# Band attention computed for pairs of heads that share a value tile, with one PSUM bank per half of the queries

### What does this kernel compute?

```python
def chunk_band_attention(q, k, v, rel_table):
    ...
    kb = jnp.concatenate([kp[:, j:j + nc] for j in range(LEFT_CHUNKS + 1)], axis=2)
    vb = jnp.concatenate([vp[:, j:j + nc] for j in range(LEFT_CHUNKS + 1)], axis=2)
    scores = jnp.einsum('bcqhd,bckhd->bhcqk', q, kb).astype(jnp.float32) * (HEAD_DIM ** -0.5)
    qi = jnp.arange(CHUNK)[:, None]
    km = jnp.arange(BAND)[None, :]
    dist = LEFT_CHUNKS * CHUNK + qi - km
    idx = jnp.clip(dist, -(CHUNK - 1), MAX_REL) + (CHUNK - 1)
    bias = rel_table[:, idx].astype(jnp.float32)
    ...
    scores = scores + bias[None, :, None]
    scores = jnp.where(valid[None, None, :, None, :], scores, NEG_INF)
    p = jax.nn.softmax(scores, axis=-1).astype(v.dtype)
    o = jnp.einsum('bhcqk,bckhd->bcqhd', p, vb)
    return o.reshape(bsz, s, D_ATTN)
```

### What was edited?

The order of units is now pair, half, head of the pair. The cut probabilities of both heads of a pair for one half of the queries lie side by side (the halo queries belong to the first half), and one product serves both heads; the first half goes to PSUM bank 6 and the second to bank 7. What is evicted is 64 rows of 130 or 128 columns for each head. The cut position tables have four slots in place of two and are cut earlier by GpSimd. In the second half the mask row is no longer added over the last 256 keys.

```diff
@@ -111,7 +111,7 @@
 LAST_G = max(i for i, (kind, _) in enumerate(CHUNKS) if kind == "g")
 
 
-ATT = [("halo", 0)] + [(h, i) for h in range(HEADS) for i in range(2)]
+ATT = [("halo", 0)] + [(2 * p + odd, i) for p in range(HEADS // 2) for i in range(2) for odd in range(2)]
 NU = len(ATT)
 TURN_LAG = 2
 S0 = P
@@ -126,14 +126,14 @@
 
 def attend_at(u):
 
-    h, half = divmod(u - 6, 2)
-    return (h, half) if 0 <= h < HEADS else None
+    n, half = divmod(u - 6, 2)
+    return (n, half) if 0 <= n < HEADS else None
 
 
 def out_at(u):
 
-    h, odd = divmod(u - 7, 2)
-    return h if not odd and 0 <= h < HEADS else None
+    n, odd = divmod(u - 7, 2)
+    return n if not odd and 0 <= n < HEADS else None
 
 
 
@@ -254,12 +254,15 @@
     near_a = m.at(R_LRU + 32768, "near_a", [4, NEAR])
     near_b = m.at(R_GW + 4736, "near_b", [3, NEAR])
     near_c = m.at(R_LRU + 30336, "near_c", [NEAR])
-    near_hi = m.at(R_Z + ZP * 4 + 2 * HEADS * Q * 4, "near_hi", [2, NEAR], F32R)
-    near_lo = m.at(R_Z + ZP * 4 + 2 * HEADS * Q * 4 + 2 * NEAR * 4, "near_lo", [2, NEAR], F32R)
+    near_at = [R_Z + ZP * 4 + 2 * HEADS * Q * 4 + 2 * NEAR * 4 * i for i in range(2)] + [
+        R_HT + 51328 + 2 * NEAR * 4 * i for i in range(2)]
+    near_hi = [m.at(o, f"near_hi{i}", [NEAR], F32R) for i, o in enumerate(near_at)]
+    near_lo = [m.at(o + NEAR * 4, f"near_lo{i}", [NEAR], F32R) for i, o in enumerate(near_at)]
     near = [near_a[:, h, :] for h in range(4)] + [near_b[:, h, :] for h in range(3)] + [near_c[:, :]]
-    PTB = (KT * Q * 4 + 31) // 32 * 32
-    pT_hi = [m.at(o, f"probsT_hi{i}", [KT, Q], F32R) for i, o in enumerate((R_LRU, R_HT + 41088))]
-    pT_lo = [m.at(o + PTB, f"probsT_lo{i}", [KT, Q], F32R) for i, o in enumerate((R_LRU, R_HT + 41088))]
+
+    PT = [(R_LRU, 6, HALO + P), (R_HT + 41088, 5, P)]
+    pT_hi = [m.at(o, f"probsT_hi{i}", [n, 2, q], F32R) for i, (o, n, q) in enumerate(PT)]
+    pT_lo = [m.at(o + n * 2 * q * 4, f"probsT_lo{i}", [n, 2, q], F32R) for i, (o, n, q) in enumerate(PT)]
     probs = m.at(R_LRU + 14464, "probs", [3, WIN])
     y_hi = m.at(R_HT + 24576, "y_hi", [KD, Q], F32R)
     y_lo = m.at(R_HT + 24576 + KD * Q * 4, "y_lo", [KD, Q], F32R)
@@ -319,6 +322,21 @@
 
     def cols_of(at, name, i):
         return cols[at, COLS[name] + i:COLS[name] + i + 1]
+
+    def probs_at(pT, u):
+
+        h, i = ATT[u]
+        return pT[i][:, 1:6, h % 2, HALO:HALO + P] if i == 0 else pT[i][:, :, h % 2, :]
+
+    def out_cols(i):
+
+        return (slice(0, HALO + P), slice(HALO + P, Q))[i]
+
+    def out_part(n, odd):
+
+        i = n % 2
+        w = (HALO + P, P)[i]
+        return bank(6 + i)[rows_of(odd), w * odd:w * odd + w]
 
     def halo_at(h):
         return slice(HB * h + HQ - HALO, HB * h + HQ)
@@ -720,17 +738,17 @@
 
             def split_near(h):
 
-                if h < 2:
+                if h < 4:
                     pool.wait_ge(y_lru_lo, 1)
                 else:
-                    pool.wait_ge(scored, 2 * h - 1)
+                    pool.wait_ge(scored, ATT.index((h - 4, 1)) + 1)
                 if h == 0:
                     pool.wait_ge(near_ready, 3)
                 if h == HEADS - 1:
                     pool.wait_ge(near_ready, 4)
-                own.did(g.tensor_copy(near_hi[:, h % 2, :], near[h]))
+                own.did(g.tensor_copy(near_hi[h % 4][:, :], near[h]))
                 own.wait()
-                g.tensor_tensor(out=near_lo[:, h % 2, :], in0=near[h], in1=f32(near_hi[:, h % 2, :]),
+                g.tensor_tensor(out=near_lo[h % 4][:, :], in0=near[h], in1=f32(near_hi[h % 4][:, :]),
                                 op=ALU.subtract).then_inc(near_split, 1)
 
             def norm_probs(u):
@@ -747,21 +765,22 @@
                     norm_probs(u - 1)
                 if u == 6:
                     tables((7,), near_c_in, 16)
-                h, odd = divmod(u + 1, 2)
-                if not odd and 2 <= h < HEADS:
-                    split_near(h)
+                if u % 4 in (1, 2) and u < 2 * HEADS - 4:
+                    split_near(2 * (u // 4 + 1) + u % 4 - 1)
                 for j in OUT_JOBS_AT.get(u, ()):
                     if j in POOL_JOBS:
                         weights_lo(j)
-                if 3 <= u <= 2 * HEADS + 1 and u % 2 == 1:
-                    h = (u - 3) // 2
-                    if h == 0:
+                if 4 <= u <= 2 * HEADS and u % 4 == 0:
+                    p = u // 4 - 1
+                    if p == 0:
                         pool.wait_ge(split_lo, 1)
-                    if h >= 2:
-                        pool.wait_ge(attended, h - 1)
-                    cols_h = slice(HALO * h, HALO * h + HALO)
-                    g.tensor_copy(pT_hi[h % 2][:, 0:5, 0:HALO], hp_hi[:, :, cols_h]).then_inc(halo_copied, 1)
-                    g.tensor_copy(pT_lo[h % 2][:, 0:5, 0:HALO], hp_lo[:, :, cols_h]).then_inc(halo_copied, 1)
+                    else:
+                        pool.wait_ge(attended, 2 * p - 1)
+                    cols_p = slice(2 * HALO * p, 2 * HALO * p + 2 * HALO)
+                    for dst, src in ((pT_hi[0], hp_hi), (pT_lo[0], hp_lo)):
+                        g.tensor_copy(dst[:, 0:5, :, 0:HALO],
+                                      src[:, :, cols_p].rearrange("p j (h q) -> p j h q", h=2)
+                                      ).then_inc(halo_copied, 1)
 
             for i in range(3):
                 pool.wait_ge(var1, i + 1)
@@ -974,22 +993,22 @@
                     return
                 h, i = ATT[u]
                 if h >= 2:
-                    act.wait_ge(attended, h - 1)
-                nc.scalar.activation(pT_hi[h % 2][:, 1 + i:6 + i, HALO + P * i:HALO + P * (i + 1)],
-                                     pair[2][:, 0:WIN].rearrange("p (j q) -> p j q", j=5), ACT.Copy
-                                     ).then_inc(split_hi, 1)
+                    act.wait_ge(attended, 2 * (h // 2 - 1) + i + 1)
+                nc.scalar.activation(probs_at(pT_hi, u), pair[2][:, 0:WIN].rearrange("p (j q) -> p j q", j=5),
+                                     ACT.Copy).then_inc(split_hi, 1)
 
             for u in range(ATT_STEPS + 1):
                 if 0 <= u - TURN_LAG < NU:
                     split_high(u - TURN_LAG)
                 if u < NU:
                     exponent(u)
-                if (h := out_at(u)) is not None:
-                    rows_h = slice(HD * (h % 2), HD * (h % 2) + HD)
-                    act.wait_ge(attended, h + 1)
-                    nc.scalar.activation(y_hi[rows_h, h // 2, :], bank(6 + h % 2)[rows_h, 0:Q], ACT.Identity,
-                                         bias=cols[rows_h, COLS["b_in"] + 2 * NA + h // 2:
-                                                   COLS["b_in"] + 2 * NA + h // 2 + 1]).then_inc(out_hi, 1)
+                if (n := out_at(u)) is not None:
+                    p, i = divmod(n, 2)
+                    act.wait_ge(attended, n + 1)
+                    for odd in range(2):
+                        step = nc.scalar.activation(y_hi[rows_of(odd), p, out_cols(i)], out_part(n, odd),
+                                                    ACT.Identity, bias=cols_of(rows_of(odd), "b_in", 2 * NA + p))
+                    step.then_inc(out_hi, 1)
                 for j in OUT_JOBS_AT.get(u, ()):
                     weights_hi(j)
             for f in range(3):
@@ -1322,9 +1341,7 @@
                 if u == 0:
                     dst, hi = hp_lo[:, :, :], hp_hi[:, :, :]
                 else:
-                    h, i = ATT[u]
-                    at = (slice(None), slice(1 + i, 6 + i), slice(HALO + P * i, HALO + P * (i + 1)))
-                    dst, hi = pT_lo[h % 2][at], pT_hi[h % 2][at]
+                    dst, hi = probs_at(pT_lo, u), probs_at(pT_hi, u)
                 n = 5 * HQ if u == 0 else WIN
                 v.tensor_tensor(out=dst, in0=pair[2][:, 0:n].rearrange("p (j q) -> p j q", j=5), in1=f32(hi),
                                 op=ALU.subtract).then_inc(split_lo, 1)
@@ -1338,14 +1355,15 @@
                     weights_lo(j)
                 if 0 <= u - TURN_LAG < NU:
                     split_low(u - TURN_LAG)
-                if (h := out_at(u)) is not None:
-                    rows_h = slice(HD * (h % 2), HD * (h % 2) + HD)
-                    dve.wait_ge(out_hi, h + 1)
-                    v.scalar_tensor_tensor(y_lo[rows_h, h // 2, :], bank(6 + h % 2)[rows_h, 0:Q],
-                                           cols[rows_h, COLS["b_in"] + 2 * NA + h // 2:
-                                                COLS["b_in"] + 2 * NA + h // 2 + 1],
-                                           f32(y_hi[rows_h, h // 2, :]), ALU.add, ALU.subtract
-                                           ).then_inc(out_lo, 1)
+                if (n := out_at(u)) is not None:
+                    p, i = divmod(n, 2)
+                    dve.wait_ge(out_hi, n + 1)
+                    for odd in range(2):
+                        at = rows_of(odd)
```

(40 more changed lines are left out.)

### What did one profiled run look like?

How to read it: one execution, slowest core, us unless ns; L and a number is a source line. 1 busy time by engine, 2 the same in 40 slices (tenths; PEclk the granted TensorE clock), 3 DMA queues, 4 the chain that set the end, 5 groups by cost and what they waited for, 6 DMA issues and landing times.

```text
span 570.9 us, 8624 instructions; the slowest of 8 cores (562.7 to 570.9 us)
## 1 busy us (share of the span) xinstructions
PE 520.6 (91%) x3175; PEld 471.7 (83%) x3175; DVE 424.6 (74%) x689; ACT 318.7 (56%) x495; POOL 208.6 (37%) x316
## 2 busy tenths in 40 slices
PE   1777999996999999999799899699999999999994
PEld 1666987786878899888699888599999999999993
DVE  5787899988676779811677545669888888888866
ACT  3577989986485577312576530064656546546520
POOL 1342647759261801930564311002331232232212
PEclk9787999998999999999999889989999999999998
DMA  7823080000002345140031181255666555555401
GB/s 220 251 91 111 1 271 25 1 1 2 1 1 84 130 123 174 43 142 9 7 106 38 49 247 36 86 182 188 204 204 214 187 185 185 184 185 185 148 2 73
DMA packets 18656, 65.30 MB, mean 114 GB/s; under 512 B 2211, under 2 KB 2739, under 8 KB 18614
## 3 DMA queue, kind: packets, MB, share of 16 engines
q1 hardware_dynamic: 18614, 64.75, 35.2%
HBM read 63.69 MB, written 1.05 MB: 113 GB/s over the span
## 4 chain that ended last, share of the span: by engine, by line
PE 68%; DVE 11%; ACT 8%; issue 5%; POOL 4%; DMA 3%; DVEq 0%; SPq 0%; POOLq 0%; ACTq 0%
PE pair L197 19%; PE pair L198 19%; PE pair L199 19%; PE pair L1665 5%; DMA raw<-in_weights 2%; PE pair L1608 2%; POOL state L642 1%; PE pair L1618 1%; DVE pair L1099 1%; ACT hT_hi L811 1%; ACT z L868 1%; DMA z<-in_x 1%; ACT pair L832 1%; POOL xc_lo L633 1%; PE pair L1475 1%
## 5 line engine op out<-in xcount | busy, mean ns | idle before, releaser
L197 PE MATMUL pair<-h1T_hi,ffn_hi 128*128 128x258 f32 x352 | 100.9, 287 | 0.5 <-DVE h1T_lo L1361 0.5
L198 PE MATMUL pair<-h1T_lo,ffn_hi 128*128 128x258 f32 x352 | 100.4, 285 | 0.0
L199 PE MATMUL pair<-h1T_hi,ffn_lo 128*128 128x258 f32 x352 | 100.3, 285 | 0.0
L802 ACT ACTIVATE ffn_hi<-raw 128x1024 fp32r<-128x1024 f32 x66 | 69.6, 1058 | 50.8 <-PE pair L199 30.3
L775 POOL TENSOR_SCALAR up<-up,cols 128x2 f32<-128x2 f32 x44 | 46.8, 1065 | 136.8 <-ACT up L1019 136.8
L1048 DVE TENSOR_TENSOR ffn_lo<-raw,ffn_hi 128x1024 fp32r<-128x1024 f32 x66 | 80.4, 1221 | 13.5 <-ACT ffn_hi L802 13.5
L197 PEld LDWEIGHTS pair<-h1T_hi,ffn_hi 128*128 128x128 f32 x352 | 67.4, 192 | 1.4 <-DVE h1T_lo L1361 0.6
L198 PEld LDWEIGHTS pair<-h1T_lo,ffn_hi 128*128 128x128 f32 x352 | 67.7, 192 | 0.8
L199 PEld LDWEIGHTS pair<-h1T_hi,ffn_lo 128*128 128x128 f32 x352 | 67.4, 191 | 0.0
L197 PE MATMUL pair<-hT_hi,wxl_hi 128*128 128x384 f32 (+2 forms) x160 | 59.4, 371 | 6.1 <-DVE xc L1099 2.4
L198 PE MATMUL pair<-hT_lo,wxl_hi 128*128 128x384 f32 (+2 forms) x160 | 58.5, 366 | 0.0
(11 more groups left out here) (229 smaller groups left out, 1356.9 us busy)
## 6 DMA issues: line engine op xcount, KB each, us to landing
raw<-in_weights SPq DMA_DIRECT2D x95, 512.0 KB, 4.3
z<-in_x SPq DMA_DIRECT2D x16, 512.0 KB, 7.9
gain<-in_ln_g SPq DMA_DIRECT2D x2, 512.0 KB, 5.8
shift<-in_ln_b SPq DMA_DIRECT2D x2, 512.0 KB, 6.6
gain<-in_ln_in_g SPq DMA_DIRECT2D x1, 512.0 KB, 10.0
shift<-in_ln_in_b SPq DMA_DIRECT2D x1, 512.0 KB, 11.7
b_out<-in_b_out SPq DMA_DIRECT2D x1, 512.0 KB, 4.9
near_a<-in_near SPq DMA_DIRECT2D x1, 512.0 KB, 4.8
```

Source lines behind the costliest of these rows:

```text
L197: pe.matmul(out, w_hi, x_hi, start=start, stop=False)
L198: pe.matmul(out, w_hi, x_lo, start=False, stop=False)
L199: return pe.matmul(out, w_lo, x_hi, start=False, stop=stop)
L802: nc.scalar.activation(hi, raw[:, j % RAW_SLOTS, :], ACT.Copy, scale=weight_scale(j)).then_inc(w_hi_done, 1)
```

### What were the times without the change?

| | |
|---|---|
| time, median of 3 runs | 571.42 us (569.37 to 573.54) |
| profiled execution: its time, span of the slowest core | 572.71 us, 570.9 us |
| TensorE busy | 520.6 us (91%), 3175 matmuls |
| VectorE, ScalarE, GpSimd busy | 424.6, 318.7, 208.6 us (74%, 56%, 37%) |
| attention on TensorE, first scores to last product by values | 269.0 to 329.3 us |
| steps of the pipeline, 284.67 to 317.23 us, by the starts of the transposes | 11 steps, 2.96 us each |
| five transposes in the chain of waits | 0.55 to 0.75 us |
| eviction of a head's result, 64x258: ScalarE, VectorE | 0.47, 0.49 us |
| cut of a w_out slice, 128x1024: ScalarE, VectorE | 1.06, 1.25 us |

### What was predicted before the run?

It took TensorE to bound the kernel where the change acts; -5.0 us for 44 matmuls, -0.6 at the end's lower clock and +1.0 for evictions made -4.6 us, so 566.8 us, 8 times in 10 between 562.5 and 571.0.

### What happened to the run time?

The kernel needs nearly the same time, 0.34% less.

The changed kernel takes 569.53 us (median), the kernel before 571.60 us in the same measurement: ratio 0.9966, 95% interval 0.9952 to 0.9980, so 2.0 us (1.1 to 2.7) faster. The time lies in the stated range, but 4.6 us of gain were forecast.

What follows compares the result with a forecast made beforehand.

Steps and rivals of the forecast that it cites:

- TensorE's saving: Attention stage: 36 fewer products and 8 fewer mask products, all 44 on TensorE's path, save 5.0 us.
- the price of a matmul: On TensorE, a narrow product costs nearly a full one: 0.112 us each for 36 products, 0.117 for 8 mask products.
- hidden except where w_out cuts share the step: Eight output evictions, each split in two: 0.2 us more on ScalarE and VectorE, hidden except there and at the end; costs about 1 us.
- The loop's floor of 2.3 us per step: Transposes, ScalarE's 0.71 and VectorE's 0.84 us before the next transposes: about 2.3 us, under TensorE's 2.65 per unit after.
- GpSimd's tables: GpSimd's earlier cuts of the position tables fit into its idle time; no gain or cost was counted.
- 0.6 us more for six matmuls at half clock at the end: Last part, overlapped by nothing, at granted clock near 0.51: its 6 missing matmuls save about 0.6 us more.
- the rival it named, half clock inside the steady part: TensorE, waiting in short gaps, gets half clock in attention; ten such microseconds add about 5 us, giving 574 us; no chance given.

### Why was the prediction wrong about the size?

**The main cause.** Merging the two heads does save TensorE's time, but the doubled evictions lengthened a loop that then set the pace. With the change, the loop transposes, hi cut, exponential, two evictions on ScalarE, two on VectorE, reciprocal, maximum, w_out cut where there is one, lo cut, next transposes but one took 6.68 us per two steps (5.56 without a w_out cut). With one eviction on each engine in place of two (the odd head's own result left out) the kernel took 565.97 us in place of 569.53, and the ten steady steps 27.17 us in place of 30.03 (from transposes 5 to 15, where a group of five transposes is one step's and the groups are numbered from 0). With all the work kept and only reordered (the lo evictions a step later on VectorE, ScalarE's w_out cuts of two steps ahead of its evictions) it took 565.93 us and the ten steps 26.3 us. Before the change they took 29.11. So at full clock the attention stage became 0.3 us shorter with the change, and 4.0 us shorter once the queues were reordered.

**TensorE's saving (5.0 us, all 44 missing matmuls on its path): right in kind, too large.** TensorE was busy for 31.99 of 32.56 us in the steady steps before (columns: us, busy time of PE, PEld, DVE, ACT and POOL with the number of instructions, granted clock, DMA share, GB/s):

```profile
284.67:317.23 32.56, 31.99 (x259) 31.77 (x260) 23.73 (x40) 21.32 (x41) 17.88 (x35) 1.00 0.20 66
```

Where it sets the pace the price of a matmul holds: between transposes 4 and 5 four are gone and 0.41 us with them. But eight of the 44 lie where another wait sets the distance. Two are gone between transposes 0 and 2, which took 4.20 us before and 4.22 after; six are gone between 14 and 15, which took 2.45 us before and 2.46 with the two queues reordered. So about 0.9 us of the 5.0 could not be saved. With the two queues reordered the attention stage took 54.4 us in place of 58.4. These 4.0 us also contain what the longer loop cost before in the steady steps (moving the lo evictions alone took 0.7 us out of them there).

**The evictions "hidden except where w_out cuts share the step", at about 1 us: this is the step that failed.** The size of the instructions was nearly right: half the width took 0.36 and 0.35 us in place of 0.47 and 0.48, which makes 0.25 and 0.22 us more for each eviction on ScalarE and VectorE, against 0.2 estimated. But they weren't hidden. Doing them twice cost 2.9 us of the ten steady steps and 0.5 us behind them, as the kernel with one eviction in place of two shows. The same splitting in the kernel before cost 0.55 us in these steps, in the two pairs with a w_out cut alone, as its other pairs stood at TensorE's 5.75 us.

**The loop's floor of 2.3 us per step: a wrong loop.** The prediction took transposes, hi cut and lo cut, and compared its 2.3 us with 2.65 us of TensorE work. This loop exists, and sets steps of 2.45 to 2.49 us in all the kernels. But the queues are in order: the exponential and the evictions stand behind the hi cut on ScalarE, and reciprocal, maximum and lo cut behind the evictions on VectorE. That closes a longer loop over two steps. It could be read in the kernel before: two pairs of steps took 6.04 and 6.35 us where the others took 5.75, and in the second of them the chain of waits already ran through exponential, eviction on ScalarE, eviction on VectorE, reciprocal, maximum, w_out cut and lo cut:

```profile
296.44 0.75 PE pair L1618 x5
...
297.82 0.88 ACT probs L965 x2
298.73 0.48 ACT y_hi L990
299.23 0.49 DVE y_lo L1344
...
300.77 1.13 DVE wo_lo L1048
301.90 0.75 DVE probsT_lo L1329
...
302.79 0.74 PE pair L1618 x5
```

**A cost the prediction hadn't counted: where an eviction's rows begin.** In the kernel before, the timeline of VectorE after an eviction of rows 0 to 63 and after one of rows 64 to 127:

```profile
293.05 0.48 DVE L1344 SCALAR_TENSOR_TENSOR y_lo<-pair,cols,y_hi 64x258 fp32r<-64x258 f32 x1 [0.30 <-ACT y_hi L990]
293.45 0.14 DVE L1318 RECIPROCAL inv_total<-total 128x1 f32<-128x1 f32 x1
293.52 0.80 DVE L1312 TENSOR_REDUCE neg_max<-pair 128x1 f32<-128x640 f32 x1
294.24 1.32 DVE L1048 TENSOR_TENSOR wo_lo<-raw,wo_hi 128x1024 fp32r<-128x1024 f32 x1
...
299.23 0.49 DVE L1344 SCALAR_TENSOR_TENSOR y_lo<-pair,cols,y_hi 64x258 fp32r<-64x258 f32 x1 [0.45 <-ACT y_hi L990]
299.75 0.16 DVE L1318 RECIPROCAL inv_total<-total 128x1 f32<-128x1 f32 x1
299.95 0.83 DVE L1312 TENSOR_REDUCE neg_max<-pair 128x1 f32<-128x640 f32 x1
300.69 1.22 DVE L1048 TENSOR_TENSOR wo_lo<-raw,wo_hi 128x1024 fp32r<-128x1024 f32 x1
```

From eviction to w_out cut it is 1.19 us in the first case and 1.46 us in the second. In the first, reciprocal and maximum start about 0.07 us before the instruction ahead has ended; in the second they start 0.03 us after it. The Trainium skill, page "VectorE: DVE Perf Modes", section "Two Vector instructions with no wait between them", has it that an instruction is held until the earlier ones finish where its inputs or output begin in another group of 32 partitions than the last ones did. This trace agrees: the 0.27 us come with the rows 64 to 127 and go with the rows 0 to 63. Before, every second head paid this; after, each step with an eviction has an odd head in it and pays. In the kernel with one eviction of 128 rows, which starts at row 0, VectorE's timeline has 1.06 us from the eviction to the w_out cut, and 1.68 us from the first of the two evictions in the changed kernel; one eviction less is 0.36 us of that.

**The start, GpSimd's tables: hardly anything.** The first five steps gained 0.74 us, of which 0.41 lie between transposes 4 and 5, where three products by values and a mask product are gone. With the tables cut later the first five steps took 12.61 us, against 12.55 with the change and 13.29 before, so the earlier cuts alone give 0.06 us. Most of the other 0.3 us, between transposes 2 and 3 (3.35 us before, 3.01 after, 3.12 with the tables cut later), thus has another cause, which was not isolated.

**The time of 2.0 us against 0.3 us in the stage.** On cores that keep the upper clock the stage went from 58.4 to 58.15 us, which is less than was timed. The rest fits the clock at the end of the stage, where some cores fall to 0.50, the lower of the two levels (1.2 GHz). TensorE had gaps ahead of the fall (on core 4 of before it was busy for 2.89 of the 4 us from 318 to 322 us), but a core with the same gaps (core 1, 2.65 us of the same 4) kept the upper level. The mean granted clock from 314 to 336 us is 0.84 on such a core before and 0.92 after (the columns are those above):

```profile
314.00:336.00 22.00, 20.19 (x121) 18.39 (x120) 9.55 (x15) 11.10 (x17) 7.78 (x9) 0.84 0.39 123
```

```profile
314.00:336.00 22.00, 18.66 (x105) 16.43 (x105) 11.09 (x19) 12.21 (x21) 6.75 (x6) 0.92 0.50 144
```

(core 4 of before, core 1 of after). That is 22 x 0.16 = 3.5 us of full clock lost before and 22 x 0.08 = 1.8 after. From the first mask product to the end of the kernel the one core whose clock fell took 302.1 us before, and the four such cores took 299.4 to 300.4 after (the two slowest of them with 0.9 us more in the first stretch); the cores that kept the clock took 298.5 to 299.8 before and 298.5 to 299.2 after. As the slowest core makes the time, these 1.7 us (302.1 - 300.4) or more can make up what the stage doesn't show. The falls are alike in all traces: the three kernels with the order of before have 0.84 wherever the clock falls, the five with the changed order 0.92. Why the fall is shorter was not isolated. It also fits that the kernel before, with its lo evictions a step later, took 572.14 us with a steady part 0.7 us shorter: its way from transposes 16 to the output product was 0.46 us longer, and in its profiled execution the clock fell on seven of the eight cores, in that of before on one. The prediction had counted 0.6 us more for six matmuls at half clock at the end; it had read the 0.51 from one core, and the seven others of that execution stayed at 1.00 there. As to the rival it named, half clock inside the steady part, it did not come: the granted clock stays 1.00 there.

### What carries over to other kernels?

In a software pipeline over in-order queues the floor of a step isn't the one loop through the shared buffer. Follow each engine's queue, and look for loops that close over two steps: an instruction put at the end of a step holds whatever its queue and the next engine's queue do first in the next one. When the bounding engine gets less to do, its neighbours lose the slack that hid their small instructions; here split evictions cost 0.55 us before and 2.9 us after, and moving them and two w_out cuts in the queues gave the whole of it back without taking out any work.

### What did the runs show of the hardware?

- Narrow evictions hardly get cheaper: 64x258 took 0.47 us on ScalarE and 0.48 on VectorE, 64x130 took 0.36 and 0.35. The 128 columns less save 0.11 and 0.13 us, which leaves about 0.25 and 0.22 us that don't depend on the width. The Trainium skill, page "VectorE: DVE Perf Modes", section "The TRN2 errata — SBUF-src ops pay a fixed extra latency per instruction", has a table with the same form for instructions from PSUM to SBUF: a fixed 172 cycles at 1.2 GHz on ScalarE and 120 at 0.96 GHz on VectorE, and one cycle per column on top. By it 128 columns are an estimated 0.11 and 0.13 us, as these rows have it; the fixed part would be an estimated 0.14 and 0.13 us, less than the 0.25 and 0.22 of these rows, and here the measurement decides.
- Merged products over two runs of columns in PSUM and in the moving operand (260 and 256 wide) follow each other at 0.12 us in the chain, as the plain ones of 258 did.
- VectorE and GpSimd delay one another on SBUF tiles: the first w_out cut took 1.54 us before, when GpSimd's scaling ran beside its first 0.5 us, and 1.23 after, with 0.1 us of that; in the kernel with the tables cut later a table copy on GpSimd took 1.38 us beside a w_out cut on VectorE, 0.40 alone.
